# Hybrid attention and RG-LRU layer on 8 cores: earlier convolutions, rope in the projections, four output-projection tiles inside attention

### What is the reference?

```
h = rmsnorm(x, g_pre_mix) * (1 + scale1) + shift1          # shift, scale, gate: silu(c) @ mod_w + mod_b
q, k, v, lx, lg = split(h @ w_in)                          # 512, 128, 128, 512, 512 columns
attn = attention(rope_2d(q), rope_2d(k), v, ...)           # 8 query heads, 2 kv heads, window or block, context, sink
xc = centred_conv(lx, conv_w, conv_b)                      # 4 taps
r, i = sigmoid(xc @ w_r + b_r), sigmoid(xc @ w_i + b_i)    # 8 blocks of 64, two directions
log_a = 8 * r * log_sigmoid(lam)
u = sqrt(-expm1(2 * log_a)) * (i * xc)
lru = (scan(exp(log_a), u) + reverse_scan(...)) * gelu(lg)
mix = concatenate([attn, lru]) @ w_out
x = x + gate1 * rmsnorm(mix, g_post_mix)
h2 = rmsnorm(x, g_pre_mlp) * (1 + scale2) + shift2
f = square(relu(h2 @ mlp_w_up)) @ mlp_w_down
x = x + gate2 * rmsnorm(f, g_post_mlp)                     # outputs: x, k, v, last states of the scans
```

### Which lines change?

The convolution of chunks 2 and 3 (projection, edges, taps, bfloat16 copy) moves 5 to 10 steps earlier in the loop, and the bfloat16 copy of chunks 0 and 1 moves from GpSimd to ScalarE. All ten rope projections now run ahead of the attention loop, interleaved with the gate-branch projections, and the gates of chunk 0 run ahead of those. Attention scores use four PSUM banks and are issued three steps ahead; the transposed mix shares a bank with one P times V output. The output projection of token tiles 0 to 3 is placed at steps 67, 72, 77 and 82 of the loop, one half a step, with its norms and residual some steps behind each. Only tiles 4 to 7 stay behind the loop. Buffers move to make room, an eighth one takes modulation weights, and the weight loads are issued at other steps. Line numbers of the kernel after differ.

```diff
-LRU_AT = {"gate0": 0, "gate1": 2, "gate2": 4, "gate3": 6, "a": 8, "a2": 9, "sqrt": 11, "ux": 12, "u": 14, "scan0": 16, "scan1": 18, "sum": 19,
-          "lx0": 1, "lx1": 5, "edges": 7, "conv0": 8, "tap0": 10, "tap1": 13, "tap2": 17, "xcb": 18}
+
+LRU_AT = {"lx0": -24, "lx1": -22, "edges": -21, "conv0": -20, "tap0": -18, "tap1": -16, "tap2": -14, "xcb": -12,
+          "gate0": 0, "gate1": 2, "gate2": 4, "gate3": 6, "a0": 7, "a1": 8, "a2": 9, "sqrt": 11, "ux": 12, "u": 14, "scan0": 16, "scan1": 18, "sum": 19}
 STEPS = [[] for _ in range(NSTEP)]
-for _c in range(1, 4):
-    for _what, _off in LRU_AT.items():
-        if _what in ("lx0", "lx1", "edges", "conv0", "tap0", "tap1", "tap2", "xcb"):
-            if _c < 3:
-                STEPS[20 * (_c - 1) + 4 + _off].append((_what, _c + 1))
-        else:
-            STEPS[20 * (_c - 1) + 4 + _off].append((_what, _c))
-
-RP_AT = {1: 5, 3: 6, 5: 7, 7: 8, 9: 9}
-MOD_AT = {6: 4, 10: 5, 22: 6, 28: 7, 36: 8, 42: 9, 50: 10, 56: 11}
-
-PRE = [("lx", n) for n in range(4)] + [("lg", m) for m in range(4)]
-for _m in range(4, 8):
-    PRE += [("gate", 2 * _m - 8), ("gate", 2 * _m - 7), ("lg", _m)]
-PRE += [("rp", j) for j in range(5)] + [("kv", t) for t in range(8)]
+for _what, _off in LRU_AT.items():
+    for _c in range(1 if _off >= 0 else 2, 4):
+        STEPS[20 * (_c - 1) + 4 + _off].append((_what, _c))
+
+OUT_AT = {67 + 5 * _t: _t for _t in range(4)}
+
+MOD_AT = {2: 4, 4: 5, 20: 6, 26: 7, 34: 8, 40: 9, 48: 10, 54: 11}
+
+PRE = [("lx", n) for n in range(4)] + [("rp", j) for j in range(5)] + [("kv", t) for t in range(8)] + [("gate", n) for n in range(8)]
+for _m in range(8):
+    PRE.append(("lg", _m))
+    if _m < 5:
+        PRE.append(("rp", 5 + _m))
...
+S_BANK = [0, 1, 2, 5]
...
-        RPC = [carve(XA, 8192 + 4096 * i, 2048, F32) for i in range(2)] + [carve(XA, 28672, 2048, F32)]
-        RPS = [carve(XA, 10240 + 4096 * i, 2048, F32) for i in range(2)] + [carve(XA, 30720, 2048, F32)]
+        RPC = [carve(XB, 56512 + 4096 * i, 2048, F32) for i in range(2)] + [carve(XA, 28672, 2048, F32)]
+        RPS = [carve(XB, 58560 + 4096 * i, 2048, F32) for i in range(2)] + [carve(XA, 30720, 2048, F32)]
...
-        X1 = [carve(XA, 4096 * t, 4096, F32) for t in range(4)] + [carve(XB, 49152 + 4096 * t, 4096, F32) for t in range(4)]
-        ET = [carve(XA, 40960 + 4096 * t, 4096, F32) for t in range(2)]
+        X1 = [carve(XA, 4096 * t, 4096, F32) for t in range(4)] + [carve(XB, 4096 * t, 4096, F32) for t in range(4)]
+        ET = HS
         XN = [STG[:, 0, :], STG[:, 1, :], RF[:, 1, :], RF[:, 2, :]] + X1[4:8]
         RL = [STG[:, i // 2, (i % 2) * 512:(i % 2) * 512 + 512] for i in range(4)]
-        EJ = carve(XA, 57344, 2048, BF16)
+        EJ = carve(XB, 18560, 2048, BF16)
+
+        OB = [PS[3] if t < 4 else PS[t % 2] for t in range(8)]
...
         def pe_S(pe, k):
             m, col, slot, ctx = UNITS[k]
             i, g = m // 2, m % 2
-            if k >= 3:
-                pe.wait_ge(p_ok, k - 2)
-            out = bank(k % 3).rearrange("p (c n) -> p c n", c=4)
+            if k >= 4:
+                pe.wait_ge(p_ok, k - 3)
+            out = bank(S_BANK[k % 4]).rearrange("p (c n) -> p c n", c=4)
...
             if c == 0:
                 pe.wait_ge(p_ok, LAST[m] + 1)
                 if m >= 2:
                     pe.wait_ge(mixa_ok, m - 1)
+                if m >= 3 and g == 1:
+
+                    pe.wait_ge(mixc_ok, i)
...
+
             pe.wait_ge(mixa_ok, 2 * i + 2)
-            if i >= 1:
-                pe.wait_ge(mixc_ok, i)
-            bb = bank(5).bitcast(BF16)
+            bb = bank(4).bitcast(BF16)
...
-        def pe_out(pe, t):
-
-            if t >= 2:
-                pe.wait_ge(e_tmp, t - 1)
-            for hf in range(2):
+        def pe_out(pe, t, halves=(0, 1)):
+
+            for hf in halves:
                 for c in range(8):
-                    ins = pe.matmul(PS[t % 2][:, hf * 512:(hf + 1) * 512], lhsT=mixT[:, c, t * 128:(t + 1) * 128], rhs=wout[:, c, hf * 512:(hf + 1) * 512], start=c == 0, stop=c == 7)
+                    ins = pe.matmul(OB[t][:, hf * 512:(hf + 1) * 512], lhsT=mixT[:, c, t * 128:(t + 1) * 128], rhs=wout[:, c, hf * 512:(hf + 1) * 512], start=c == 0, stop=c == 7)
+            if 0 in halves and 1 not in halves:
+                return
             ins.then_inc(e_mm, 1)
...
-            pe.wait_ge(d_wlg, 16)
-            for m in range(8):
-                if m == 4:
-                    pe.wait_ge(d_gatew, 16)
-                if m >= 4:
-                    pe_gates(pe, 0, m - 4)
-                pe_lg(pe, m)
...
+            pe.wait_ge(d_gatew, 16)
+            for r in range(4):
+                pe_gates(pe, 0, r)
+            pe.wait_ge(d_wlg, 16)
+            for m in range(8):
+                pe_lg(pe, m)
+                if m < 5:
+                    pe_rp(pe, 5 + m)
             pe.wait_ge(d_ident, 16)
             pe.wait_ge(d_masks, 16)
             pe.wait_ge(glg_ok, 8)
-            pe.wait_ge(rp_out, 5)
+            pe.wait_ge(rp_out, 10)
...
-            pe_S(pe, 0)
-            pe_S(pe, 1)
+            for k in range(3):
+                pe_S(pe, k)
             for t in range(NSTEP):
-                if t + 2 == FIRST[6]:
-                    pe.wait_ge(rp_out, 6)
-                if t + 2 == FIRST[8]:
-                    pe.wait_ge(rp_out, 10)
-                if t + 2 < NU:
-                    pe_S(pe, t + 2)
+                if t + 3 < NU:
+                    pe_S(pe, t + 3)
...
-                if t in RP_AT:
-                    pe_rp(pe, RP_AT[t])
...
+                if t in OUT_AT:
+                    u = OUT_AT[t]
+                    if u == 0:
+                        pe.wait_ge(d_wout, 16)
+                        pe.wait_ge(modadd, 8)
+                        pe.wait_ge(tanh_ok, 32)
+                        pe.wait_ge(lx_cp, 8)
+                        pe.wait_ge(mixl_ok, 4)
+                    else:
+                        pe.wait_ge(e_tmp, u)
+                    pe.wait_ge(mixc_ok, u + 1)
+                    pe_out(pe, u, (0,))
+                if t - 1 in OUT_AT:
+                    pe_out(pe, OUT_AT[t - 1], (1,))
...
-            pe.wait_ge(d_wout, 16)
             pe.wait_ge(fst_cp, 1)
             pe.wait_ge(mixa_ok, 16)
             pe.wait_ge(mixc_ok, 8)
-            pe.wait_ge(modadd, 8)
-            pe.wait_ge(mixl_ok, 4)
-            for t in range(6):
-                pe_out(pe, t)
+            pe_out(pe, 4)
+            pe_out(pe, 5)
+            pe.wait_ge(e_tmp, 4)
             for q in range(4):
                 pe_xnT(pe, q)
+            pe.wait_ge(e_tmp, 5)
             pe_out(pe, 6)
             for q in range(4, 8):
                 pe_xnT(pe, q)
+            pe.wait_ge(e_tmp, 6)
             pe_out(pe, 7)
...
+        def act_xcb(act, c):
+            act.wait_ge(conv, 3 * c + 3)
+            act.activation(out=XCB[c % 2], in_=XC[c % 2], func=AF.Copy).then_inc(xcb_ok, 1)
...
-            act_lru(act, 0, 5)
+            act_xcb(act, 0)
             act.wait_ge(vones_ok, 1)
             for t in range(NTT):
                 act.wait_ge(kv_mm, t + 1)
                 act.activation(out=V[:, t, :, 0:64], in_=bank(BANK[("kv", t)])[:, 128:256].rearrange("p (g n) -> p g n", g=2), func=AF.Copy).then_inc(v_cp, 1)
                 act.activation(out=KVS[t], in_=bank(BANK[("kv", t)])[:, 0:256], func=AF.Copy).then_inc(kv_cp, 1)
+            for r in range(4):
+                act_lru(act, 0, r)
+            act_xcb(act, 1)
+            for r in range(4, 7):
+                act_lru(act, 0, r)
+            for m in range(8):
+                act.wait_ge(lg_mm, m + 1)
+                act.activation(out=GLG[:, m // 2, (m % 2) * 512:(m % 2) * 512 + 512], in_=bank(BANK[("lg", m)]), func=AF.Gelu).then_inc(glg_ok, 1)
             act.wait_ge(d_sinks, 16)
...
+            act.wait_ge(rp_out, 10)
...
+                if t - 2 in OUT_AT:
+                    act_sq(act, OUT_AT[t - 2], OUT_AT[t - 2])
+                if t - 4 in OUT_AT:
+                    act_sq2(act, OUT_AT[t - 4], OUT_AT[t - 4] + 1)
...
-            for step in range(NTT + 1):
-                if step < NTT:
...
+            act_sq(act, 4, 4)
+            act_sq(act, 5, 4)
+            act_h2(act, 0)
+            act_h2(act, 2)
+            act_sq2(act, 4, 6)
+            act_sq(act, 6, 5)
+            act_h2(act, 4)
+            act_h2(act, 6)
+            act_sq2(act, 5, 7)
+            act_sq(act, 7, 6)
+            act_sq2(act, 6, 8)
+            act_sq2(act, 7, 8)
...
+        def dve_x1(dve, t):
+
+            xt, tmp = X1[t], ET[t % 2]
+            dve.wait_ge(e_rstd, t + 1)
+            if t >= 2:
+                dve.wait_ge(e_x1, t - 1)
+            else:
+                dve.wait_ge(mixl_ok, 4)
+            dve.scalar_tensor_tensor(out=tmp, in0=OB[t][:, :], scalar=stat[:, 17 + 2 * t:18 + 2 * t], in1=gg1, op0=ALU.mult, op1=ALU.mult).then_inc(e_tmp, 1)
+            dve.wait_ge(d_xe[t // 4], 16)
```

(166 more changed lines are left out.)

19 lines of the change are left out of this document (removed).

### Where does the old version spend its time?

The page is one execution under the profiler, slowest core; times in us unless marked ns, Lnnn a source line. Parts: engine busy times, 40 slices in busy tenths (PEclk is TensorE's granted clock), DMA queues, the critical chain, the costliest instruction groups (busy, mean ns, idle before and its releaser), DMA issues.

```text
span 534.3 us, 6781 instructions; the slowest of 8 cores (526.9 to 534.3 us)
## 1 busy us (share of the span) xinstructions
PE 423.0 (79%) x2280; PEld 202.7 (38%) x2315; DVE 213.4 (40%) x302; ACT 213.9 (40%) x399; POOL 84.8 (16%) x78
## 2 busy tenths in 40 slices
PE   0311799568866778787985699999999899999994
PEld 0311644413322433333443264444444344444441
DVE  0310474953492492761663554444344011111111
ACT  3800558424775857852664443333333011111111
POOL 0420042864615113030001000100000000000000
PEclk9955799969956855855998799999999999999998
DMA  7999999200199983727691950099970222211110
GB/s 195 284 159 174 172 184 169 80 1 1 20 161 163 202 205 69 120 50 218 110 297 47 168 107 2 0 156 163 168 145 1 80 79 80 77 71 68 66 74 39
DMA packets 13953, 61.76 MB, mean 116 GB/s; under 512 B 2368, under 2 KB 4960, under 8 KB 9312
## 3 DMA queue, kind: packets, MB, share of 16 engines
q0 software_dynamic: 5728, 35.88, 40.6%
q1 hardware_dynamic: 8192, 25.45, 14.1%
HBM read 87.75 MB, written 9.45 MB: 182 GB/s over the span
## 4 chain that ended last, share of the span: by engine, by line
PE 65%; DVE 10%; DMA 9%; issue 7%; ACT 4%; POOL 4%; SPq 0%; DVEq 0%; ACTq 0%; POOLq 0%
PE ps L510 21%; PE ps L525 21%; PE ps L319 8%; DMA XB<-mod_w_p 6%; PE ps L388 4%; DMA RF<-x_p 3%; PE ps L355 3%; PE ps L370 2%; PE ps L400 2%; POOL XA L903 1%; PE ps L347 1%; DVE XB L770 1%; PE ps L275 1%; PE ps L314 1%; DVE XA L854 1%
## 5 line engine op out<-in xcount | busy, mean ns | idle before, releaser
L525 PE MATMUL ps<-XB,XA 128*128 128x512 bf16 x501 | 110.1, 380 | 2.5 <-DVE XA L871 1.9
L525 PEld LDWEIGHTS ps<-XB,XA 128*128 128x128 bf16 x512 | 50.0, 98 | 62.6 <-issue 2.4
L871 DVE TENSOR_TENSOR XA<-STG 128x512 bf16<-128x512 f32 x64 | 44.1, 692 | 65.3 <-ACT STG L667 65.3
L667 ACT ACTIVATE STG<-ps 128x512 f32<-128x512 f32 x64 | 38.2, 597 | 75.8 <-PE ps L510 73.8
L355 PE MATMUL ps<-XA,XB 64*128 64x512 bf16 x76 | 38.6, 515 | 23.1 <-ACT XB L534 13.2
L510 PE MATMUL ps<-RC,RD 128*128 128x512 bf16 x252 | 55.4, 380 | 0.2
L319 PE MATMUL ps<-RC,XA 128*128 128x512 bf16 x203 | 49.4, 398 | 2.0 <-DVE RC L808 1.4
L677 ACT ACTIVATE STG<-ps 128x1024 bf16<-128x1024 f32 x8 | 8.2, 1023 | 100.0 <-PE ps L525 100.0
L881 DVE SCALAR_TENSOR_TENSOR STG<-ps,stat,RF 128x1024 f32<-128x1024 f32 x8 | 10.3, 1284 | 94.7 <-ACT stat L681 94.7
L510 PEld LDWEIGHTS ps<-RC,RD 128*128 128x128 bf16 x256 | 25.0, 98 | 30.2
L510 PE MATMUL ps<-RC,XA 128*128 128x512 bf16 x125 | 29.8, 396 | 6.6 <-DVE RC L787 6.3
(11 more groups left out here) (159 smaller groups left out, 546.5 us busy)
## 6 DMA issues: line engine op xcount, KB each, us to landing
XB<-w_down_p POOLq DMA_DIRECT2D x8, 1024.0 KB, 22.1
XA<-mod_w_p POOLq DMA_DIRECT2D x7, 1024.0 KB, 12.3
XB<-mod_w_p POOLq DMA_DIRECT2D x4, 1024.0 KB, 21.1
RD<-w_up_p POOLq DMA_DIRECT2D x4, 1024.0 KB, 16.8
STG<-x_scratch SPq DMA_DIRECT2D x8, 512.0 KB, 3.2
y<-STG SPq DMA_DIRECT2D x8, 512.0 KB, 2.6
STG<-x_p SPq DMA_DIRECT2D x1, 2048.0 KB, 11.0
RF<-x_p SPq DMA_DIRECT2D x1, 2048.0 KB, 16.8
```

The costliest lines, as they stand in the source:

```text
L525: ins = pe.matmul(PS[t % 4][:, hf * 512:(hf + 1) * 512], lhsT=actT[:, c, t * 128:(t + 1) * 128], rhs=wdn[:, c, hf * 512:(hf + 1) * 512], s ...
L667: act.activation(out=RL[n % 4], in_=bank(n % 4 if n < 12 else n % 8), func=AF.Relu).then_inc(f_relu, 1)
L871: dve.tensor_tensor(out=actT[:, c, th * 512:th * 512 + 512], in0=rl, in1=rl, op=ALU.mult).then_inc(f_act, 1)
```

### How long did it take before?

| what | before |
|---|---|
| time, median of 3 runs | 534.73 us (533.93 to 535.28) |
| profiled execution: its own time, span of its slowest core | 535.83 us, 534.3 us |
| spans of the 8 cores | 526.9 to 534.3 us |
| TensorE matmul busy | 423.0 us (79% of the span) |
| VectorE, ScalarE, GpSimd busy | 213.4, 213.9, 84.8 us |
| chain that ended last | TensorE 65%, VectorE 10%, DMA 9%, issue 7%, ScalarE 4%, GpSimd 4% |

### What did the forecast say?

Three stretches carry the sum: projections, attention with TensorE nearly full, and output projection with norms; dense TensorE work follows. Terms -23 +20 +3 -13 +5 -7 = -15 us give about 519, stated as 518 us for a possibly raised clock, range 506 to 530.

### Did it help?

Slower: a run takes 0.85% more time than it did.

The kernel became slower: 539.64 us (median of 4 runs, 537.77 to 539.79) against 534.73 us, a ratio of 1.0085 with a 95% interval of 1.0060 to 1.0111. The profiled execution of after took 539.79 us; its slowest core spans 538.2 us. Times are medians of all executions; the ratios leave out the few in which one die or both ran at a lower granted clock.

The account below looks back on a forecast made before the run.

Parts of the forecast that it names:

- the steps up to the sixth mix transpose: Projections and attention before the moved tiles: 13 us saved by rope, 7 us by convolutions and score banks, less 5 us.
- the four tiles moved into attention: Output projection of tiles 0 to 3: 23 us less behind the loop, 20 plus 3 us more inside attention.
- the up projection, said to be left alone: From the first up-projection matmul on: dense TensorE work that the change does not touch.
- 64 matmuls: Output-projection matmuls of the four tiles, now in attention, where TensorE is nearly full: 412 ns on average, 20 us added.
- one wait: Inside attention: the moved tiles wait for the last recurrent chunk, 3 us added.
- The first term: Stretch behind the loop, 49 us: four tiles fewer leave 26 us (matmuls 14, transposes 7, waits about 5), 23 us less.
- rope out of the loop: Attention: five of nine rope groups leave, about 17 us of TensorE at its slow clock, 13 us counted as saved.
- the earlier convolutions and the fourth score bank: Attention: no waits on the bfloat16 copy, some of the 13.2 us on exponentials gone; 7 us saved.
- a longer projection stage: Ahead of attention: moved rope matmuls cost 8.7 us, partly under the 8.6 us wait for GpSimd's rope; 5 us added.
- Rope's 17 us: Attention: TensorE time of the five rope groups leaving, matmuls of 434 ns at its slow clock; 13 us of it counted.
- The waits on the bfloat16 copy: Attention: two waits, 3.1 and 2.0 us, that the earlier convolutions take away, within the 7 us counted.
- The other side: Rope, gelu, recurrence queue 15 us instead of 5 ahead of attention; tiles stall exponentials, 10 us more: 538 us; slower 0.09.

### Why was the prediction wrong?

It forecast 518 us, 3% faster, with a range of 506 to 530 us. The time was 539.64 us, 0.9% slower. Its sum came to 15 us saved; the marks in the two traces add up to 4.0 us lost. Three parts make the difference of 19 us: the steps up to the sixth mix transpose (the TensorE transpose of the sixth of eight attention output tiles) saved 6.0 us instead of 15; the four tiles moved into attention, priced at nothing net, cost 5.0 us; and the up projection, said to be left alone, grew by 5.0 us. The last part decides the sign: with its wait taken away the kernel was 0.6 to 0.7% faster than before.

**The main cause of the slower time lies in a stretch that the prediction left alone.** It said that dense TensorE work follows the first up-projection matmul and is not touched. In fact that stretch grew from 116.3 to 121.3 us on the profiled cores. The normed rows of the last tiles overwrite the residual, so they must wait until the residual has been stored to memory, and the transposes on TensorE inside the up projection wait for them. Before, the last store was issued at 296.31 us, 1.6 us ahead of the first up matmul, and took 13.3 us; the rows had to wait for it until 309.73 us, but TensorE only came to the transposes at 311.99 us. VectorE's timeline of before, 300 to 312 us, and two lines of TensorE's:

```profile
309.73 0.75 DVE L782 TENSOR_SCALAR XB<-XB,stat 128x1024 f32<-128x1024 f32 x1 [3.00 <-DMA x_scratch<-XB]
```

```profile
297.93 1.01 PE L510 MATMUL ps<-RC,XA 128*128 128x512 bf16 x2 [6.28 <-DVE RC L787]
...
311.99 1.04 PE L400 MATMUL ps<-identf,XB 128*128 128x128 f32 x8
```

After, the new order starts the up projection without waiting for the last tile, at 296.93 us, 3.2 us ahead of that store. TensorE's lead over the store grew by 4.8 us. Its matmuls ahead of the transposes also took 12.25 us instead of 14.1 us: with 1.5 us of idle time ahead of them instead of 6.3 us, the granted clock from 297.0 to 309.3 us was 1.00 and not the 0.80 of before:

```profile
297.00:309.30 12.30, 11.15 (x43) 4.79 (x45) 4.74 (x7) 3.79 (x9) 0.00 (x0) 0.80 1.01 181
```

The old margin of 1.5 us did not hold that; VectorE could write the rows at 312.98 us and TensorE stood still for 4.81 us. TensorE's timeline of after:

```profile
296.93 12.25 PE L522 MATMUL ps<-RC,XA 128*128 128x512 bf16 x56 [1.49 <-DVE RC L839]
313.99 1.94 PE L403 MATMUL ps<-identf,XB 128*128 128x128 f32 x8 [4.81 <-DVE XB L834]
```

Then TensorE's clock fell. The windows of after around the wait (as in the window above: stretch, length, busy us of TensorE, weight loads, VectorE, ScalarE, GpSimd, then granted clock, DMA share and GB/s):

```profile
297.00:309.30 12.30, 12.18 (x56) 5.32 (x55) 6.39 (x8) 6.51 (x16) 0.57 (x2) 1.00 0.89 161
309.30:313.90 4.60, 0.00 (x0) 0.00 (x0) 0.92 (x2) 0.60 (x1) 0.00 (x0) 0.71 1.07 183
313.90:322.00 8.10, 8.02 (x40) 5.31 (x41) 4.37 (x7) 2.50 (x4) 0.00 (x0) 0.74 0.63 124
```

It is granted in full up to the wait and at 0.71 and 0.74 on average in and behind it, a mix of its levels of 1.2 and 2.4 GHz; the eight transposes and eight matmuls behind it took 4.8 us, 2.2 us more than in a run without the wait (2.6 us). The Trainium skill, "TensorE: Matmul & The Clock Gate", part 1, calls half rate the default state that activity releases; the trace agrees, with 1.94 us for eight transposes behind the idle time and 0.87 us for the next eight.

Two runs show that this is the cause. With the normed rows in memory of their own the kernel took 531.22 us, 8.4 us less; with the rows where they were and only the weight loads issued after the last store, it took 532.47 us, 7.2 us less, as the 512 KB store then landed in 2.9 instead of 12.7 us. In both, the up projection took 113.8 us on all eight cores (first matmul to the start of the last), against 117.2 to 123.3 us with the wait. Either edit alone turns the slower kernel into one that is 0.6 to 0.7% faster than before. The store was slow because loads of 1 MB ran beside it from another queue, two issued 4 us ahead of it and one 2 us behind. The Trainium skill, "DMA: Bandwidth & Descriptors", section "Queues, rings and completion order", has each DMA engine take turns between the queues that have work, a packet at a time; the trace agrees that the store advanced beside the loads, with 144 packets of its queue and 247 of theirs between 300 and 313 us.

**The four tiles inside attention pay back only what they cost; the sum had said no more.** The prediction took 23 us off the stretch behind the loop and charged 20 us for 64 matmuls and 3 us for one wait, so nothing net. The first term was right in size (27.5 us less by the trace from the first tile behind the loop on; by the medians of the eight cores, 21 us less from the end of the loop on). The matmuls were right too, 21.4 us, though the mean of 412 ns that it read for them was that of the stretch behind the loop, where they then lay. What was missing is every wait from tile to tile. In the last steps of the loop hardly any scores are left (7 of 76 in before), and the stretch from the sixth mix transpose to the first output tile took only 13.5 us before: there was no idle time of TensorE of that size to fill. The windows of that stretch, before and after, in the same columns as above:

```profile
235.52:249.00 13.48, 10.06 (x79) 5.40 (x81) 3.06 (x12) 6.53 (x12) 3.98 (x3) 0.50 0.44 86
```

```profile
229.55:275.49 45.94, 27.65 (x141) 11.64 (x142) 15.54 (x24) 18.57 (x44) 5.45 (x5) 0.76 0.51 128
```

Square, norm and residual of a tile, which TensorE waits for behind the loop, were waited for inside the loop too: TensorE sat idle for 18.3 us there, where it sat idle for 3.4 us before. The largest piece, 6.8 us, was a copy of the last states that stood behind the fourth tile's second square on ScalarE; with only that wait moved the kernel took 534.47 us, 5.2 us less. That one accumulator instead of two sets the pace is not shown: a second accumulator alone gave 537.45 us, too near to after to tell. With the store's wait out of both, the kernel took 531.22 us with the four tiles inside and 531.92 us with them behind the loop, 0.9928 and 0.9942 of before with overlapping intervals; the loop ended 23 us later and the stretch behind it was 23 us shorter. So the net of nothing held there. Whether the tiles inside would pay with the 6.8 us wait gone as well was not run.

**The steps ahead of that were sized too high, and this is the largest part of the miss.** The prediction counted 13 us for rope out of the loop and 7 us for the earlier convolutions and the fourth score bank, less 5 us for a longer projection stage, so 15 us, all of its gain. The longer stage was about right (3.5 us). Scores to the sixth mix transpose took 9.5 us less instead of 20, so 6.0 us net. With the four tiles put back behind the loop and all of this kept, the kernel took 531.73 us, 3.0 us less than before (ratio 0.9941, 0.9917 to 0.9966): that run leaves these steps alone at work, and it did not bring 15 us either. The windows from the first score to the sixth mix transpose, before and after, and the projection matmuls of after in it:

```profile
111.27:235.52 124.25, 97.21 (x612) 40.74 (x620) 68.14 (x117) 78.63 (x119) 40.15 (x30) 0.72 0.57 106
```

```profile
114.81:229.55 114.74, 88.75 (x581) 37.04 (x582) 67.09 (x104) 77.70 (x121) 23.82 (x20) 0.70 0.61 115
```

```profile
L320 PE MATMUL ps<-RC,XA 128*128 128x512 bf16 x32 | 10.2, 476 | 0.0
```

TensorE was busy for 8.5 us less and idle for about as long (27.0 us before, where eight matmul records are missing, and 26.0 us after). Rope's 17 us in the prediction was 40 matmuls at their mean duration of 434 ns; matmuls overlap, and all 70 of that row kept TensorE busy for 19.5 us, so 40 of them are about 11 us, an estimate from that row. The row's busy time fell by 9.3 us, to 10.2 us. The waits on the bfloat16 copy went, as said, but others took their place: the waits of scores on exponentials, which were to shrink, grew from 13.2 to 17.0 us in this stretch, and TensorE, ready for the sixth transpose, waited 4.0 us for VectorE, which was in the scans of the last recurrent chunk; before it had waited 1.7 us there. So what TensorE gained in waits ran into the queues of ScalarE and VectorE. How the 9.5 us split between rope, convolutions and the fourth bank is read from the trace alone; no run took them apart.

**The other side**, 538 us, lies near the measured time by luck: it was a queue of 15 us ahead of attention (attention began 3.5 us later) and 10 us of exponentials stalled behind the squares of the tiles. Stalls came, about 15 us of idle time more than before, but nearly all of it TensorE waiting for the tiles' residuals, the last recurrent chunk and the state copy; scores waited 1.3 us for exponentials there. Without the store's wait these stalls left the kernel at 531.22 us, faster than before.

### What carries over to other kernels?

A stretch into which work is to be moved has to have idle time of that size on the engine that does the work: read its length and its idle time first, and price the work with the waits of its own chain, not its busy time alone. Price matmuls that leave by the busy time of their row, not by count times mean duration, and do not book a wait as saved before you know what the engine meets next: here the named waits went, and TensorE's idle time from the first score to the sixth mix transpose stayed at 27.0 and 26.0 us. When a stage is made to start earlier, list what its first instructions need from stores and loads that used to end unseen, and read the margin from the rows of before: here 1.5 us between normed rows (309.73 + 0.75 us) and transposes (311.99 us). A buffer that is overwritten in place behind a store makes compute wait for that store; give it memory of its own, or issue large loads behind the store.

### What was not expected of the hardware?

A 512 KB store took 2.9 us with no load beside it and 12.7 us beside loads of 1 MB from another engine, two issued 4 us ahead of it and one 2 us behind. A wait of 4.8 us on TensorE cost 7.0 us in all, as the matmuls behind it took 2.2 us longer; the clock granted over the next 8 us was 0.74.
